# Weight stream of a decoder layer: the middle in 17 loads of six pieces instead of 34 loads of three

**Trace summary.** The page is one execution under the profiler, slowest core; times in us unless marked ns, Lnnn a source line. Parts: engine busy times, 40 slices in busy tenths (PEclk is TensorE's granted clock), DMA queues, the critical chain, the costliest instruction groups (busy, mean ns, idle before and its releaser), DMA issues.

```text
span 543.7 us, 4137 instructions; the slowest of 8 cores (540.4 to 543.7 us)
## 1 busy us (share of the span) xinstructions
PE 406.5 (75%) x1824; PEld 148.3 (27%) x1824; DVE 35.9 (7%) x115; ACT 32.2 (6%) x81; POOL 23.8 (4%) x42
## 2 busy tenths in 40 slices
PE   0999989985858686766867586677759668685785
PEld 0343434522212241321322222222213123131231
DVE  0201133204000000000000000000000000000003
ACT  0000122300010000000000000000000000000010
POOL 3850000000000000000000000000000000000000
PEclk9999999998898898879978978898799789888899
DMA  8999999999999999999999999999999999999994
GB/s 234 338 336 331 331 330 331 332 338 336 340 340 332 333 336 340 345 327 338 342 338 342 338 339 335 338 341 338 344 330 338 338 321 350 324 336 329 327 324 163
DMA packets 11545, 178.66 MB, mean 329 GB/s; under 512 B 1284, under 2 KB 1540, under 8 KB 2824
## 3 DMA queue, kind: packets, MB, share of 16 engines
q1 hardware_dynamic: 11232, 177.27, 96.9%
q10 hardware_dynamic: 296, 1.13, 0.8%
HBM read 177.87 MB, written 0.52 MB: 328 GB/s over the span
## 4 chain that ended last, share of the span: by engine, by line
DMA 98%; DVE 1%; issue 0%; PE 0%; SPq 0%; DVEq 0%
DMA raw<-in_w_rows 98%; PE ps L624 0%; DVE y_row L558 0%; DVE y_row L545 0%; DVEq L142 0%; SPq L287 0%; SPq L277 0%; DVE stats L490 0%; DVE meanvar L493 0%; SPq L289 0%; DVE stats L479 0%; DVE rstd L499 0%
## 5 line engine op out<-in xcount | busy, mean ns | idle before, releaser
L602 PE MATMUL ps<-raw,x1t 128*64 128x512 f32 x704 | 202.0, 727 | 94.2 <-DMA raw<-in_w_rows 93.5
L602 PEld LDWEIGHTS ps<-raw,x1t 128*64 128x64 f32 x704 | 56.5, 162 | 225.4 <-DMA raw<-in_w_rows 118.3
L612 PE MATMUL ps<-raw,hm 128*64 128x384 f32 (+2 forms) x480 | 77.8, 468 | 14.2 <-DMA raw<-in_w_rows 14.2
L612 PEld LDWEIGHTS ps<-raw,hm 128*64 128x64 f32 x480 | 34.0, 144 | 68.0 <-issue 52.2
L612 PE MATMUL ps<-raw,o_cols 128*64 128x512 f32 x128 | 30.0, 599 | 4.1 <-DMA raw<-in_w_rows 4.1
L523 DVE TENSOR_TENSOR hm<-sg,ps 128x256 f32<-128x256 f32 x11 | 4.6, 422 | 381.2 <-ACT sg L385 381.2
L602 PE MATMUL ps<-raw,head 128*64 128x512 f32 x128 | 29.4, 598 | 0.0
L378 ACT ACTIVATE gu_rows<-ps 128x512 f32<-128x512 f32 x11 | 6.6, 597 | 357.1 <-PE ps L602 357.1
L318 POOL TENSOR_SCALAR bias<-head 64x192 f32<-64x192 f32 x32 | 21.9, 684 | 10.2 <-DMA head<-in_head 7.6
L587 PE MATMUL ps<-raw 128*128 128x512 f32 x32 | 17.3, 689 | 0.0
L721 PE MATMUL ps<-y_row,pick 4*128 4x512 f32 x8 | 7.2, 1069 | 12.7 <-DMA y_row<-in_ln 12.7
(11 more groups left out here) (77 smaller groups left out, 108.1 us busy)
## 6 DMA issues: line engine op xcount, KB each, us to landing
raw<-in_w_rows SPq DMA_DIRECT2D x34, 3072.0 KB, 18.7
raw<-in_w_rows SPq DMA_DIRECT2D x29, 2048.0 KB, 12.5
raw<-in_w_rows SPq DMA_DIRECT2D x4, 1024.0 KB, 10.4
raw<-in_w_rows SPq DMA_DIRECT2D x4, 512.0 KB, 11.5
raw<-in_w_rows SPq DMA_DIRECT2D x2, 768.0 KB, 11.7
raw<-in_x_halo ACTq DMA_DIRECT2D x1, 1024.0 KB, 11.0
head<-in_head SPq DMA_DIRECT2D x1, 632.0 KB, 9.6
raw<-in_w_rows SPq DMA_DIRECT2D x2, 256.0 KB, 11.0
```

The costliest lines, as they stand in the source:

```text
L602: step = nc.tensor.matmul(ps[half(h), bank, :], lhs(piece.part, b), slot[:, columns(2 * b + h)], start=first, stop=last)
L612: step = nc.tensor.matmul(ps[half(h), bank, 0:width], lhs, slot[:, cols], start=first, stop=last)
```

**Starting point.**

| what | value |
| --- | --- |
| time, median of 3 runs | 542.53 us (542.1 to 544.15) |
| span of the profiled execution, slowest core | 543.7 us |
| spans of its 8 cores | 540.4 to 543.7 us |
| TensorE matmul busy | 406.5 us (75%) |
| VectorE, ScalarE, GpSimd busy | 35.9, 32.2, 23.8 us |
| SyncE's queue, waits for a load to land | 449.3 us at L287, 45.0 us at L289 |
| SyncE's queue, waits for TensorE to use a slot | 0.8 and 0.3 us |
| DMA | 178.66 MB, mean 329 GB/s |
| share of the DMA in the chain that ended last | 98% |
| loads of three pieces | 34 of 3072 KB, 18.7 us from issue to landing |
| loads of two pieces | 29 of 2048 KB, 12.5 us from issue to landing |

**Reference program.**

```python
def swiglu_ffn(x, w_gate_up, w_down):
    g, u = jnp.split(x @ w_gate_up, 2, axis=-1)
    return (jax.nn.silu(g) * u) @ w_down

y = swa_sink_attention(x, a_w_in, a_sinks, a_w_out)      # 32 heads of 64, 4 kv heads, window 128
x = layer_norm(ALPHA * x + y, ln_g[0], ln_b[0])
x = layer_norm(ALPHA * x + swiglu_ffn(x, ffn_w_gate_up, ffn_w_down), ln_g[1], ln_b[1])
```

**Patch.** One constant: the width of the loads between piece 36 and piece 138 goes from 3 to 6. The number of these loads falls from 34 to 17, their rows grow from 24 KB to 48 KB for each partition, and, as `landed_before` takes the limit of what is on its way from the widths of this load and the one before, 12 pieces are on their way instead of 6. TensorE waits for six pieces at once. The ring, the order of the pieces, the matmuls and the loads outside the middle are the same.

```diff
--- before.py
+++ after.py
@@ -38,7 +38,7 @@
 
 SINGLES = 4
 
-WIDE = 3
+WIDE = 6
 
 Load = namedtuple("Load", "first count")
 
```

**Outcome.** The kernel needs nearly the same time, 0.2% more.

The changed kernel takes 543.78 us, the median of 20 runs (541.92 to 546.17), against 542.77 us for the kernel before (20 runs, 541.67 to 544.18). The ratio is 1.002 with a 95% interval of 1.001 to 1.0029: a small loss, not the small gain that was forecast.

The account below looks back on a forecast made before the run. The prediction took the weight stream as the bound where the change acts. Its one gain was about 2 us over 102 pieces, with the end unchanged; it expected 541.0 us, range 538.0 to 543.5 us, without writing out a sum.

Parts of the forecast that it names:

- the stream sets the time: Middle of the kernel: bound by the weight stream, DMA engines busy throughout 200 to 400 us at about 338 GB/s.
- deeper queueing gives nothing: Middle of the kernel: fewer waits and more bytes on their way have no idle DMA time to fill.
- each load has a fixed cost, worth 2 us for 17 loads: Middle: removing 17 loads saves an estimated 0.02 us a piece, 2 us over 102 pieces.
- 1/2 - 1/3 equals 1/3 - 1/6: Middle: going from 24 to 48 KB rows gains the same 0.02 us a piece as from 16 to 24 KB.
- the rates of the two stretches, 328 and 338 GB/s: Alternative basis for the gain in the middle: these rates would give twice the 2 us.
- TensorE keeps up: Middle: six pieces take TensorE 11 us, perhaps 14, against 18.7 us between landings; slots are freed before they are wanted.
- The lag at the end of the middle: When loads of two pieces begin again, TensorE is some 14 us behind and catches up in about ten of 34 pieces.
- The strongest way to slower: Middle: TensorE at half clock, 3.4 us a piece, holds slots; 0.1 us a piece or more, to 550 us; slower: 0.09.

**Why the prediction was wrong.**

The forecast was 541.0 us, 1.5 us faster than the 542.53 us known then; measured were 543.78 against 542.77 us, 1.0 us slower (ratio 1.002, 1.001 to 1.0029), and outside the range of 538.0 to 543.5 us.

**The main cause.** The saving of 2 us that the forecast rested on is not there, and the loads of six are themselves moved more slowly. Both were shown on a second chip, where the whole change cost 1.9 us (535.96 against 534.03 us, ratio 1.004, 1.0026 to 1.0054). With the DMA engines busy for the whole of the middle in both kernels, all cores of the kernel before moved 345 GB/s and those of the changed kernel 343.6 in the mean. The mean of the cores is 1.5 us longer there (532.45 against 530.9 us), of which the lower rate gives an estimated 1.3 us; the slowest core is 2.0 us longer (534.2 against 532.2 us), as the cores stand further apart. With everything of the change but the wide loads (12 pieces on their way, TensorE in bursts of six, 24 KB rows) the rate was 344 to 345 GB/s again and the kernel at 1.0013 (1.0004 to 1.0022) instead of 1.004 of the time before. So about 1.4 of the 1.9 us go with the wide loads. Why the engines move them more slowly, by their row length or by the size of a DMA, was not settled.

On the first chip, where the forecast was made and the change cost 1.0 us, the lower rate does not show: the middle of the one profiled execution of each kernel ran at 338.4 GB/s before and 339.4 after, and the execution before was an unusually long one (mean of its cores 542.4 us, after 541.1). That its loss has the same cause is likely but not shown.

**That the stream sets the time** was right: the queue waits 456 us for landings and under 2 us for TensorE's slots.

**That deeper queueing gives nothing** was right. Four loads of three on their way instead of two took 1.0002 (0.9993 to 1.001) of the time before.

**That each load has a fixed cost, worth 2 us for 17 loads,** is the step that failed: the one term that made the forecast faster. It was taken from one kernel, by comparing the stretch with 24 KB rows (3.09 to 3.13 us a piece) with the stretches with 16 KB rows at its start and end (3.11 to 3.19). But those stretches differ in more than the rows. Tested with the row size alone, 16 KB rows in the middle with the same six pieces on their way cost 0.2 us (1.0007, 0.9998 to 1.0017, so 0.9 us at most) where this rule demanded 2.1. In that kernel's trace the same 16 KB rows pass at 342.5 GB/s at the start of the stream and at 346.4 in the middle, where 24 KB rows pass at 346.1: it is the stretch that differs and not the row. The Trainium skill, in DMA: Bandwidth & Descriptors, Anatomy of one DMA, puts a fixed cost of about 2 us on one DMA, measured there for DMAs that GpSimd issues, and says that it is mostly the wait for the receipt of the last write. Here SyncE issues the loads, and with another load behind each in the queue 17 more of them cost 0.2 us in all.

**That 1/2 - 1/3 equals 1/3 - 1/6, so the next step gives as much again,** carried the mistake on to a size that the kernel had never run. The forecast also said that the rates of the two stretches, 328 and 338 GB/s, would give twice the gain; they give 3.20 and 3.10 us a piece, which by the same rule would be nearly 10 us and not 4. That a span of 2 to 10 us came out of the same comparison was a sign that it did not measure the row size. The forecast allowed that it gives nothing, not that it costs: from 24 to 48 KB the rate of the rows fell from 346.1 to 344.4 GB/s on the second chip.

**That TensorE keeps up** was right, and its numbers came out partly by luck. Six pieces were forecast at 14 us, 11 at the full clock and the rest for a first piece at half clock, though one such piece adds only 1.5 us. They took 13.7 us in one burst, all of it at a clock of 0.81 that the forecast did not have, and 14.1 in the next, which began at half clock and went on at 0.81, against 18.5 us between landings. The lag at the end of the middle was worked off within some ten pieces, as forecast (TensorE works without a pause from 440.4 to 476.4 us). The strongest way to slower, TensorE stuck at its lower clock and holding the slots, did not happen: its clock fell in the mean (0.76 against 0.81 over the eight cores from 200 to 250 us), and the queue still waited under 2 us for it. The loss came by a way that had not been named at all.

**What to carry to other kernels.**

Once the DMA engines are busy for the whole of a stretch and at least one load is always waiting behind the one that runs, fewer and wider loads have next to nothing left to save: here 16 KB and 24 KB rows were equal within 0.2%, and 48 KB rows lost 0.2 to 0.4%. Don't read a cost per load from two stretches of one kernel that differ in more than the load; change the load alone. And before comparing two traces for a difference of a microsecond, check where each profiled execution stands among the timed runs of its kernel, with a span held against spans.

**What the runs showed of the hardware.**

- Two chips, the same program: 542.8 and 534.2 us. The DMA engines move 338 GB/s on one and 345 GB/s on the other, busy all the time on both; and the loss by the loads of six was 0.2% (0.1 to 0.29) on one and 0.4% (0.26 to 0.54) on the other. In the two traces of the first chip the rate of the wide rows did not fall (339.9 and 340.1 GB/s), so the lower rate is shown on the second chip alone.
- A busy DMA engine need not be at its own limit. In the packet records of the kernel before on the second chip the fastest rows of 24 KB pass at 303 ns for 8 KB, which would be 433 GB/s for 16 engines, an estimate; the median is 360 ns and the mean 379. With 48 KB rows, in the changed kernel, the fastest are as fast (302), the median is 377 and the mean 381. Only the mean says what the stream loses: for 16 KB rows in the middle the median is 341 and the mean 378, so the median moves with the row length where the rate does not. The Trainium skill, in HBM Reference, Specifications (TRN2), gives about 358 GB/s as a core's share of the memory that two cores read together; the 338 to 345 GB/s measured here lie just below it.
- The same bytes in loads of 64 partitions instead of 128 pass at 205 GB/s instead of 342, and the kernel takes 38% longer.
- TensorE's granted clock stood at 0.81 for a stretch of steady work in the changed kernel's slowest core (222 to 228 us), between its two levels of 1.2 and 2.4 GHz. The Trainium skill, in TensorE: Matmul & The Clock Gate, Part 1, tells of a limit to 13/16 of the clock for a whole die once three of its cores multiply densely. The value of 0.81 agrees; that it takes the whole die does not agree with these traces, where it takes pairs of cores. In the changed kernel's first trace cores 5 and 6 belong to the same die and are both dense, and one is limited and the other not:

```profile
core 5: us, PE busy (x) PEld busy (x) DVE busy (x) ACT busy (x) POOL busy (x), PEclk, DMA share, GB/s
60.00:90.00 30.00, 28.29 (x145) 12.01 (x142) 9.18 (x43) 7.76 (x26) 0.00 (x0) 1.00 0.99 331
core 6: us, PE busy (x) PEld busy (x) DVE busy (x) ACT busy (x) POOL busy (x), PEclk, DMA share, GB/s
60.00:90.00 30.00, 29.95 (x126) 11.67 (x124) 7.72 (x35) 6.61 (x23) 0.00 (x0) 0.81 0.99 337
```

Cores 6 and 7 stand at 0.81 from 25 us on, cores 4 and 5 come down to it only at 104 us, each pair within half a microsecond.
